# Two attention branches, a convolution branch and their norms: projections, norms, head scalings and four modulation products in another order

## The chip, the cores and the metric

The kernel runs on one core of one Trainium2 chip. The metric is the device time of one execution in microseconds (us); the median of three runs before the change is 1745.07 us, from 1744.42 to 1746.12. All data are float32.

## The reference

Two layers of a transformer block work on 256 latent tokens and 256 context tokens of width 1024. The first layer updates both token sets (four tiles of 128 rows), the second needs only the latent tokens' result (two tiles), though context tokens still give keys and values. Cut to what matters here:

```python
mod = silu(c) @ w_mod[l] + b_mod[l]            # 6 rows of 1024: sh1, sc1, g1, sh2, sc2, g2
h = rms_norm(x, norm1_g) * (1 + sc1) + sh1
cq, ckv, kpe, conv_in, gq, gk, gv, gates = split(h @ w_in)   # one projection, 8 parts

# multi-head latent attention (MLA), 8 heads of 64 + 32
q  = rms_norm(cq)  @ w_uq;   kv = rms_norm(ckv) @ w_ukv
q, k = per-head rms_norm with gains, rotary positions on the last 32
# conv branch
y = a * sigmoid(g);  y = depthwise_conv(y, 31 taps)
o_conv = silu(layer_norm(y)) @ conv_w_o
# grouped-query attention (GQA), 8 query heads and 2 key heads of 64
q_g, k_g = per-head rms_norm with gains, rotary positions

merged = sig(gates0)*(o_mla @ w_o) + sig(gates1)*o_conv + sig(gates2)*(o_gqa @ w_o)
x = x + g1 * (merged @ w_out)
x = x + g2 * moe(rms_norm(x) * (1 + sc2) + sh2)       # 16 experts, top 2
```

The rows sh1 to g2 of both layers come from twelve products, the modulation pairs: pair i yields 1024 of the 12 x 1024 values for the latent and the context vector together. Pairs 0 and 1 are wanted at once; pairs 6 and 7 are the second layer's sh1 and sc1, pairs 8 to 11 its other four.

## The kernel before, in words

The kernel is written engine by engine (one block each for SyncE's queue, TensorE, ScalarE, VectorE and GpSimd), and every engine runs its instructions in the order in which they are written. Semaphores tie them together. The eight banks of PSUM are handed out by `Banks`: `plan_layer` plans for each product which bank it gets and in what turn (`lo` is banks 0 to 3, `hi` 4 to 7); a writer waits until the last reader has freed the bank (`wait_free`), a reader until it is full.

Weights go through four SBUF slabs of 2 MB in a ring. `slabs(l)` gives the order; SyncE's queue loads slab n when the last product from slab n-4 is done.

One layer up to the experts is done in this order by TensorE (PE):

1. Projections of h, tile by tile: b1 and b2 (the conv input), b0 (latents of MLA), b4 and b3 (GQA's keys, values and queries), then g10, the first half of the conv branch's gate.
2. Transposes of the normalised latents (bank key `cT`) and of the conv output `cv` (`cvb`), then g11, the gate's second half.
3. Transposes of the layer-normalised conv output (`zT`, out of `ybuf`), then MLA's up-projections (`uq`, `ukv`).
4. The conv branch's output projection (`branch(1, ...)`, two halves of T tiles; T is 4 in the first layer and 2 in the second).
5. GQA, then MLA. An attention runs over units, one for each head and query tile, by `attn_order`. In step i of it stand the scores of unit i (`s`), the transposed softmax of unit i-2 (`pT`), and the product with the values of unit i-3 (`pv`); one step before a new head begins stand the transposes of its queries (`head`), and VectorE (DVE) copies these into `headT`, which the scores of that head need.

In the first layer one modulation pair stands in each GQA head (pairs 2 to 9) and in each of the first two MLA heads (10, 11): 64 rows of a matmul with two columns of weights, four additions on DVE, and DMAs by GpSimd (POOL) that store the result and fetch the bias of the pair after next.

DVE does in the projections' time the 31-tap convolution (L1316, L1319), then `cn` (norm of the latents), `statistics(parts_a)` and `gains(parts_a)` (norms and rotary positions of GQA's q and k and of kpe), the conv output's layer norm (L1420 to L1430), `statistics(parts_b)`, and then `gains(parts_b, t)` for each of four tiles, with the products of the conv branch with its gate (`conv_branch`, L1405) among them. `parts_b` are MLA's q and k, so only MLA needs `gains(parts_b)`. Tiles 0 and 1 are latent tokens and get rotary positions; tiles 2 and 3 don't. In the second layer tiles 2 and 3 have only keys.

ScalarE (ACT) takes the banks out: among others the roots for these norms (L962, L964, L979, L998), the sigmoids of the conv gate (`conv_gate`, L971), the copies of `cT` (L977), the silu into `zT` (L984) and MLA's up-projections (L874, L995, L996). A change of function family costs it a table load.

The helper lines are L547 (transposes), L553 (all other products of this part), L534 (modulation on PE), L1168 (its additions on DVE).

Of the kernel before, what the change touches and what calls it, by code (L numbers as in the profile page):

```python
# [13 lines left out]
P = 128  # L14
D, SEQ, CTX, DEPTH = 1024, 256, 256, 2
# [50 lines left out]
HEADP = 2  # L66

# [50 lines left out]
def backbone(nc, a, consts, out):  # L118
    with ExitStack() as ctx:
# [36 lines left out]
        headT = sb("headT", o, [2, 2, NT * P])  # L156
        htile = sb("htile", o, [2, D]); o += 2048
# [23 lines left out]
        colg = small("colg", [3])  # L181
        crows = small("crows", [CC])
# [51 lines left out]
        chosen = [(xg0[:], yg0[:]), (xg1[:], yg1[:]), (xg2[:], yg2[:]), (xg[:], yg[:])]  # L234
        ropt = sb("ropt", m0 + 4 * W_CQKV + 1024 + 2048 + 2048 + 256, [4, 256])
        kpe = sb("kpe", m0 + 4 * W_CQKV + 1024 + 2048 + 2048 + 1280, [NT, ROPE])
        stat = sb("stat", m0 + 4 * W_CQKV + 1024 + 2048 + 2048, [NT, 35])
# [33 lines left out]
        def slabs(l):  # L271
# [60 lines left out]
        def plan_layer(l):  # L332
# [19 lines left out]
            for t in range(T):  # L352
                bank.plan((l, "g", 1, 0, t), lo)
# [4 lines left out]
            for t in range(T):  # L358
                bank.plan((l, "g", 1, 1, t), lo)
# [44 lines left out]
        def attn_order(l, kind, scores_last=False):  # L404
# [106 lines left out]
        def _(pe):  # L511
# [15 lines left out]
            def modulation(i):  # L527

                key = (0, "mod", i)
                halves = [wait_slab(pe, -1 if i < HEADP else 0, f"m{i}{u}") for u in range(2)]  # L530
# [25 lines left out]
            for l in range(DEPTH):  # L556
# [37 lines left out]
                for t in range(T):  # L594
                    project("g10", t, HALF, key=(l, "g", 1, 0, t))
# [8 lines left out]
                for t in range(T):  # L604
                    project("g11", t, HALF, key=(l, "g", 1, 1, t))
                for t in range(T):
# [9 lines left out]
                for t in range(NT):  # L616
# [4 lines left out]
                    for hf in range(2):  # L621
                        product((l, "ukv", t, hf), [cT[:, 2, t * P:(t + 1) * P]], [ukv[:, hf * HALF:(hf + 1) * HALF]], HALF)

# [13 lines left out]
                for kind in ("gqa", "mla"):  # L637
# [3 lines left out]
                    for i, step in attn_order(l, kind):  # L641
# [9 lines left out]
                        if step == "mod":  # L651
                            modulation(i)
                            continue
# [209 lines left out]
        def _(act):  # L863
# [21 lines left out]
            for l in range(DEPTH):  # L885
# [94 lines left out]
                conv_gate(1)  # L980
                for c in range(4):
                    key = (l, "zT", c)
                    bank.wait_full(act, key)
# [885 lines left out]
```

## Time and profile before

| what | value |
|---|---|
| median of three runs | 1745.07 us (1744.42 to 1746.12) |
| profiled execution, its own time | 1749.7 us |
| span of that execution in the trace | 1747.9 us |
| PE busy | 1542.7 us, 88% |
| DVE busy | 612.3 us, 35% |
| ACT busy | 343.8 us, 20% |
| mean granted PE clock | 0.929 of full speed |
| PE waited for ACT's cT, in all | 11.1 us, 2 times, longest 9.8 |
| PE waited for DVE's headT, in all | 8.4 us, 4 times, longest 6.2 |

The profiled execution took 1749.7 us, 4.6 us (0.3%) more than the median; its span is 1747.9 us, so 1.8 us lie around it. An engine's busy time is summed over the span. PE counts as busy at both of its clock levels, 2.4 GHz (granted clock 1.0) and 1.2 GHz (0.5), so stretches at the lower level hide in the busy time. A row of the timeline gives the start, the length, engine, line, operation, tiles, the number of instructions merged into it, and in square brackets the idle time ahead of it with the instruction that ended it.

### The profile page before, as it was taken

To read this page: it belongs to the slowest core of one execution; us is meant where nothing else is said; L and a number is where in the kernel's file an instruction comes from. 1 tells how busy PE (TensorE), PEld (TensorE's weight loads), DVE (VectorE), ACT (ScalarE), POOL (GpSimd) and SP (SyncE) were. 2 spreads that over 40 slices of the span, in tenths; PEclk is the share of its full clock that TensorE was granted. 3 is DMA by queue.
4 is the path that set the end of the run, shared out by engine and by line. 5 is a ranking of instruction groups with operands and counts; after the bars stand their busy time and mean duration, and the time that the engine had idled before them with its cause. 6 is when DMAs were issued, how large, how long until landed. Compare 5 with 4: busy or idle time off the path is not lost.

```text
span 1747.9 us, 17567 instructions
## 1 busy us (share of the span) xinstructions
PE 1542.7 (88%) x6601; PEld 787.3 (45%) x6601; DVE 612.3 (35%) x1556; ACT 343.8 (20%) x716; POOL 109.4 (6%) x186
## 2 busy tenths in 40 slices
PE   2499979999999999839998884999899996899998
PEld 1246434566854444613343331464467444444343
DVE  0308977454611112411010003597543114212112
ACT  1112023233620001201111111214254011111111
POOL 3000000332000000120000011000000000000000
PEclk9799989899999999769999887999699996899999
DMA  9313112798710317519989988223200457499995
GB/s 335 137 51 124 48 49 97 253 362 312 282 43 18 127 63 274 198 55 397 341 318 400 396 333 298 97 83 140 96 1 32 144 193 275 170 386 392 397 392 211
DMA packets 155420, 363.56 MB, mean 208 GB/s; under 512 B 7072, under 2 KB 11552, under 8 KB 155344
## 3 DMA queue, kind: packets, MB, share of 16 engines
q1 hardware_dynamic: 139632, 318.69, 49.4%
q0 software_dynamic: 12400, 32.80, 5.1%
q10 hardware_dynamic: 3312, 11.03, 1.6%
q8 instruction: 52, 0.85, 0.2%
q14 instruction: 24, 0.20, 0.0%
HBM read 345.07 MB, written 17.42 MB: 207 GB/s over the span
## 4 chain that ended last, share of the span: by engine, by line
PE 37%; DVE 8%; DMA 7%; SPq 3%; issue 1%; ACT 0%; POOL 0%; DVEq 0%; POOLq 0%; ACTq 0%
PE bank L737 17%; PE bank L553 13%; DMA slab<-in_moe_w_up 6%; SPq L441 3%; DVE cv L1319 3%; PE bank L547 2%; PE bank L777 2%; PE bank L772 2%; PE bank L706 0%; DMA y_d<-yg 0%; DVE tmp L1364 0%; DMA yg<-y_d,rowY 0%; PE bank L829 0%; DVE hh L1659 0%; DVE stat L1365 0%
## 5 line engine op out<-in xcount | busy, mean ns | idle before, releaser
L553 PE MATMUL bank<-slab,hT 128*128 128x512 f32 (+2 forms) x1312 | 536.3, 567 | 4.6 <-ACT hT L874 3.1
L553 PEld LDWEIGHTS bank<-slab,hT 128*128 128x128 f32 x1312 | 249.7, 191 | 277.9 <-issue 268.3
L737 PE MATMUL bank<-slab,xgT 128*64 128x512 f32 x1216 | 284.8, 626 | 30.9 <-DMA slab<-in_moe_w_up 19.8
L737 PEld LDWEIGHTS bank<-slab,xgT 128*64 128x64 f32 x1216 | 101.7, 144 | 210.2 <-issue 210.2
L737 PE MATMUL bank<-slab,hhT 128*64 128x512 f32 x608 | 134.7, 595 | 1.4
L1319 DVE SCALAR_TENSOR_TENSOR cv<-ypad,convc,cv 128x512 f32<-128x512 f32 (+1 forms) x240 | 127.2, 616 | 0.0
L553 PE MATMUL bank<-headT 64*128 64x512 f32 (+3 forms) x192 | 98.2, 597 | 12.2 <-DVE headT L1456 8.4
L1481 DVE TENSOR_TENSOR tmp<-bank,sgt 128x512 f32<-128x512 f32 x24 | 16.6, 692 | 220.7 <-ACT sgt L1049 220.7
L737 PEld LDWEIGHTS bank<-slab,hhT 128*64 128x64 f32 x608 | 46.7, 137 | 76.5 <-issue 72.8
L1462 DVE TENSOR_REDUCE mxs<-bank 128x1 f32<-128x512 f32 (+1 forms) x96 | 57.6, 600 | 49.9 <-PE bank L553 48.4
L534 PE MATMUL bank<-slab,sT 128*2 128x256 f32 x768 | 50.3, 420 | 27.3 <-DMA slab<-in_w_mod 27.3
L1659 DVE TENSOR_TENSOR hh<-bank,sg 128x512 f32<-128x512 f32 x11 | 7.6, 692 | 186.4 <-PE bank L737 186.4
L874 ACT ACTIVATE probT<-bank 128x512 f32<-128x512 f32 (+1 forms) x96 | 50.4, 525 | 105.5 <-PE bank L547 105.5
L547 PE MATMUL bank<-cst,htile 128*128 128x128 f32 x112 | 19.8, 338 | 50.6 <-DVE htile L1267 50.6
L1026 ACT ACTIVATE prob<-bank,nmax 128x512 f32<-128x512 f32 (+1 forms) x96 | 58.9, 614 | 27.5 <-DVE nmax L1463 26.8
L547 PEld LDWEIGHTS bank<-cst,prob 128*128 128x128 f32 x320 | 39.2, 148 | 47.6 <-issue 46.0
L1049 ACT ACTIVATE sgt<-bank 128x512 f32<-128x512 f32 x24 | 14.3, 597 | 220.6 <-PE bank L553 220.6
L547 PE MATMUL bank<-cst,prob 128*128 128x128 f32 x320 | 56.2, 292 | 0.0
L777 PE MATMUL bank<-ynear,combT 128*128 128x512 f32 x80 | 39.1, 635 | 9.3 <-DVE ynear L1227 9.3
L553 PE MATMUL bank<-gkv,probT 128*128 128x64 f32 x320 | 45.9, 289 | 0.1
L1168 DVE TENSOR_TENSOR modq<-bank,biasq 2x256 f32<-2x256 f32 x48 | 20.2, 420 | 72.0 <-PE bank L534 71.6
L1216 DVE TENSOR_TENSOR hh<-bank,sg 128x512 f32<-128x512 f32 x8 | 5.5, 692 | 112.4 <-PE bank L737 112.4
(293 smaller groups left out, 1476.8 us busy)
## 6 DMA issues: line engine op xcount, KB each, us to landing
slab<-in_moe_w_gate SPq DMA_DIRECT2D x32, 2048.0 KB, 20.9
slab<-in_moe_w_up SPq DMA_DIRECT2D x32, 2048.0 KB, 19.6
slab<-in_moe_w_down SPq DMA_DIRECT2D x32, 2048.0 KB, 19.3
slab<-in_w_mod SPq DMA_DIRECT2D x24, 2048.0 KB, 11.1
slab<-in_w_in SPq DMA_DIRECT2D x18, 2048.0 KB, 7.9
y_d<-normg POOLq DMA_DIRECT2D x1, 8192.0 KB, 28.9
slab<-in_w_out SPq DMA_DIRECT2D x4, 2048.0 KB, 10.0
y_d<-yg ACTq DMA_DIRECT2D x11, 512.0 KB, 6.3
```

The lines of the kernel that those rows point to most:

```text
L441: sp.dma_start(dst, src).then_inc(m_in[slot], 16)
L534: mm = pe.matmul(pb(key)[32 * j:32 * j + 2, 0:QUAD], sT[:, k:2 * KC:KC], halves[j // 2][:, k, j % 2 * QUAD:(j % 2 + 1) * QUAD], start=k == ...
L547: mm = pe.transpose(pb(key)[0:n, c:c + k], src, ident[0:k, 0:k])
L553: mm = pe.matmul(pb(key)[0:rows, c:c + n], lhs[k], rhs[k], start=k == 0, stop=k == len(lhs) - 1)
L737: mm = pe.matmul(out[v * CAP:(v + 1) * CAP, :], lhs[:, k, v * CAP:(v + 1) * CAP], cols(slab[slots[v]], k), start=k == 0, stop=k == n - 1)
L772: mm = pe.matmul(X[hf][:, c * P:(c + 1) * P], htile[:, t, (4 * hf + c) * P:(4 * hf + c + 1) * P], pick[:, t, :], start=t == 0, stop=t == T ...
L777: return pe.matmul(SUMS[2 * t + hf][:], combT[:, t, :], ynear[:, hf * HALF:(hf + 1) * HALF], start=first, stop=True, skip_group_check=True)
L874: bank.read(act.activation(dst, src, ACT.Copy), key)
L1026: bank.read(act.activation(prob[:, i % 2, 0:n * P], pb(key)[:, 0:n * P], ACT.Exp, bias=nmax[:, i % 4:i % 4 + 1], scale=scale, accum_out=rs ...
L1168: ins = TT(modq[rows, i % 2, :], pb(key)[rows, 0:QUAD], biasq[rows, i % 2, :], ALU.add)
L1319: ins = STT(out=acc, in0=src, scalar=convc[:, c, w:w + 1], in1=acc, op0=ALU.mult, op1=ALU.add)
L1462: step(dve.reduce_max(mxs[:, i % 4:i % 4 + 1], pb(key)[:, 0:n * P], AX))
```

## The change

Seven edits, in the same places for both layers unless it says otherwise:

- PE: g11's projection follows g10's at once (bank plan and products); the `zT` transposes move behind MLA's up-projections.
- ACT: the roots at L962 and L964 move behind `conv_gate(0)`; then come `cT`'s copies, `conv_gate(1)`, and the roots for `stat` and `mv`. The silu into `zT` moves behind the copies of MLA's up-projections.
- DVE: the conv output's layer norm moves ahead of `gains(parts_a)`, right behind `statistics(parts_a)`.
- DVE: `conv_branch` is done in one piece behind `statistics(parts_b)`; `gains(parts_b, t)` leaves this place and goes into GQA, ahead of the `pv` step of the last unit of head t, for t = 0 to 3.
- Modulation: the first layer keeps pairs 2 to 7, one in each of GQA's first six heads; the second layer gets pairs 8 to 11 in its GQA's first four heads. Their slabs, bias loads and stores move with them. MLA has none.
- POOL starts the bias loads when `st` reaches 3 (behind `statistics(parts_b)`), not at the end of all gains.
- Buffers: the layer norm writes a tile of its own, `yln`, and `kpe`, `stat` and a rotary scratch tile `ropb` get other places, so that the new order overwrites nothing.

```diff
+MODS = (range(HEADP, NPAIR + 2), range(NPAIR + 2, DEPTH * NPAIR))
...
-            if l == 0:
-                for i in range(HEADP, DEPTH * NPAIR):
-                    for u in range(2):
-                        yield f"m{i}{u}", [(mod_cols(i, u), HALF)], (0, "mod", i)
+            for i in MODS[l]:
+                for u in range(2):
+                    yield f"m{i}{u}", [(mod_cols(i, u), HALF)], (l, "mod", i)
...
-                if l == 0 and i % QT[l] == 1 and i < len(U):
-                    pair = HEADP + (0 if kind == "gqa" else H) + i // QT[l]
-                    if pair < DEPTH * NPAIR:
-                        yield pair, "mod"
+                if kind == "gqa" and i % QT[l] == 1 and i // QT[l] < len(MODS[l]):
+                    yield MODS[l][i // QT[l]], "mod"
...
-                for t in range(T):
-                    project("g10", t, HALF, key=(l, "g", 1, 0, t))
+                for hf in range(2):
+                    for t in range(T):
+                        project(f"g1{hf}", t, HALF, key=(l, "g", 1, hf, t))
...
-                for t in range(T):
-                    project("g11", t, HALF, key=(l, "g", 1, 1, t))
-                for t in range(T):
-                    bank.wait_read(pe, (l, "cvb", t))
-                for c in range(4):
-                    transposes((l, "zT", c), [(ybuf[:, t, c * P:(c + 1) * P], t * P) for t in range(T)])
...
+                for t in range(T):
+                    bank.wait_read(pe, (l, "cvb", t))
+                for c in range(4):
+                    transposes((l, "zT", c), [(yln[:, t, c * P:(c + 1) * P], t * P) for t in range(T)])
...
-                act.wait_ge(s["csq"], 3)
-                act.activation(cstat[:], cstat[:], ACT.Sqrt).then_inc(s["csq"], 1)
-                act.wait_ge(s["st"], 1)
-                act.activation(stat[:, :, 0:HEAD_A], stat[:, :, 0:HEAD_A], ACT.Sqrt).then_inc(s["st"], 1)
...
                 conv_gate(0)
+                act.wait_ge(s["csq"], 3)
+                act.activation(cstat[:], cstat[:], ACT.Sqrt).then_inc(s["csq"], 1)
...
+                conv_gate(1)
+                act.wait_ge(s["st"], 1)
+                act.activation(stat[:, :, 0:HEAD_A], stat[:, :, 0:HEAD_A], ACT.Sqrt).then_inc(s["st"], 1)
...
+                conv_branch(0, range(T))
+                conv_branch(1, range(T))
                 dve.wait_ge(s["st"], 4)
                 step(dve.reciprocal(stat[:, :, HEAD_A:35], stat[:, :, HEAD_A:35]))
-                for t in range(NT):
-                    gains(parts_b, t)
-                    if t < T:
-                        conv_branch(0, [t])
-                dve.sem_inc(s["nrm"], 1)
-                conv_branch(1, range(T))
+                dve.wait_ge(s["nrm"], 2)
...
                         elif stage == "pv":
+                            if kind == "gqa" and i % T == T - 1 and i // T < NT:
+                                gains(parts_b, i // T)
+                            if kind == "gqa" and i == NT * T:
+                                dve.sem_inc(s["nrm"], 1)
```

What stands in a row on ACT in the first layer, behind the copies of GQA's queries. Before (`cstat` and `stat` are the roots for the latents' and GQA's norms, `merged` the sigmoids of the conv gate, `cT` the latents' transposes, `mv` the layer norm's root, `zT` the silu):

```order
L962 ACTIVATE cstat<-cstat 128x8
L964 ACTIVATE stat<-stat 128x4x11
L971 ACT_TABLE_LOAD
L971 ACTIVATE merged<-bank 128x512 x4
L977 ACTIVATE cT<-bank,colg 128x512 x3
L979 ACT_TABLE_LOAD
L979 ACTIVATE mv<-mv 128x4
L971 ACT_TABLE_LOAD
L971 ACTIVATE merged<-bank 128x512 x4
L984 ACT_TABLE_LOAD
L984 ACTIVATE zT<-bank,convc 128x512 x4
```

Of the change, the same stretch:

```order
L966 ACTIVATE merged<-bank 128x512 x4
L969 ACT_TABLE_LOAD
L969 ACTIVATE cstat<-cstat 128x8
L974 ACTIVATE cT<-bank,colg 128x512 x3
L966 ACT_TABLE_LOAD
L966 ACTIVATE merged<-bank 128x512 x4
L977 ACT_TABLE_LOAD
L977 ACTIVATE stat<-stat 128x4x11
L980 ACTIVATE mv<-mv 128x4
L874 ACTIVATE q_tm<-bank 128x512
```

The copies of `cT` no longer stand behind the root for `stat`, and the silu has left the stretch; it now stands behind the last `v_tm` copy.

PE in the first layer, from g10's products on (`slab,hT` are g10 and g11, `cst,ybuf` and `cst,yln` the `zT` transposes, `slab,cT` MLA's up-projections, `slab,zT` the conv branch's output). Before:

```order
L553 MATMUL bank<-slab_50,hT 128x512 x32
L547 MATMUL bank<-cst,cqkv 128x128 x12
L547 MATMUL bank<-cst,cv 128x128 x16
L553 MATMUL bank<-slab_51,hT 128x512 x32
L547 MATMUL bank<-cst,ybuf 128x128 x16
L553 MATMUL bank<-slab_52,cT 128x512 x2
```

Of the change, the same place and, behind the dots, its end:

```order
L553 MATMUL bank<-slab_50,hT 128x512 x32
L553 MATMUL bank<-slab_51,hT 128x512 x32
L547 MATMUL bank<-cst,cqkv 128x128 x12
L547 MATMUL bank<-cst,cv 128x128 x16
L553 MATMUL bank<-slab_52,cT 128x512 x2
...
L547 MATMUL bank<-cst,yln 128x128 x16
L553 MATMUL bank<-slab_49,zT 128x512 x32
```

g11 now stands ahead of the transposes, and nothing stands any more between the `zT` transposes and the product that reads `zT`.

DVE in the first layer's GQA, from the scores of the third unit of a head on (`mxs` and `nmax` are the softmax's maximum, `rinv` and `o_tm` the division by its sum in `pv`, `headT` the copy of the next head's queries). Before:

```order
L1462 TENSOR_REDUCE mxs<-bank 128x1
L1463 TENSOR_SCALAR nmax<-mxs 128x1
L1466 RECIPROCAL rinv<-rsum 128x1
L1470 TENSOR_SCALAR o_tm<-bank,rinv 128x64
L1456 COPY headT<-bank 64x512
```

Of the change, in the first layer's GQA at the tile that follows the two with rotary positions:

```order
L1457 TENSOR_REDUCE mxs<-bank 128x1
L1458 TENSOR_SCALAR nmax<-mxs 128x1
L1372 TENSOR_TENSOR kfull<-kfull,stat 128x8x64
L1372 TENSOR_TENSOR q_tm<-q_tm,stat 128x8x64
L1372 TENSOR_TENSOR q_tm<-q_tm,stat 128x8x32
L1374 TENSOR_TENSOR kfull<-kfull,qkg 128x8x64
L1374 TENSOR_TENSOR q_tm<-q_tm,qkg 128x8x64
L1374 TENSOR_TENSOR q_tm<-q_tm,qkg 128x8x32
L1465 RECIPROCAL rinv<-rsum 128x1
L1469 TENSOR_SCALAR o_tm<-bank,rinv 128x64
L1451 COPY headT<-bank 64x512
```

Six instructions stand ahead of the copy of the next head's queries, and at the two tiles with rotary positions twelve.

## Rows read from the trace of the kernel before

**Rows 1.** Timeline, PE, first layer, from the conv transposes to GQA's first scores

```profile
234.03 2.82 PE L547 MATMUL bank<-cst,cv 128*128 128x128 f32 x12 [9.76 <-ACT cT L977]
236.65 27.79 PE L553 MATMUL bank<-slab,hT 128*128 128x512 f32 x64
264.27 1.91 PE L547 MATMUL bank<-cst,ybuf 128*128 128x128 f32 x16
266.02 17.35 PE L553 MATMUL bank<-slab,cT 128*128 128x512 f32 x48
283.21 20.76 PE L553 MATMUL bank<-slab,zT 128*128 128x512 f32 x48
...
313.38 1.09 PE L553 MATMUL bank<-headT 64*128 64x512 f32 x2 [0.73 <-DVE headT L1456]
```

**Rows 2.** Timeline, ACT, first layer: table load and silu into zT

```profile
265.09 1.28 ACT L984 ACT_TABLE_LOAD   x1
266.38 2.79 ACT L984 ACTIVATE zT<-bank,convc 128x512 f32<-128x512 f32 x4
```

**Rows 3.** Timeline, DVE, first layer, norms and gains

```profile
230.52 0.29 DVE L1373 TENSOR_TENSOR gkv<-gkv,stat 128x128 f32<-128x128 f32 x1
...
247.05 2.50 DVE L1420 BATCH_NORM_STATS2 bnst<-bank 128x6 f32<-128x512 f32 x4 [0.15 <-DVE gq L1375]
...
271.38 0.69 DVE L1364 TENSOR_TENSOR tmp<-kfull 128x512 f32<-128x512 f32 x1 [17.76 <-ACT v_tm L996]
...
275.67 0.69 DVE L1364 TENSOR_TENSOR tmp<-kfull 128x512 f32<-128x512 f32 x1 [0.78 <-ACT v_tm L996]
...
289.24 0.69 DVE L1373 TENSOR_TENSOR kfull<-kfull,stat 128x512 f32<-128x512 f32 x1
...
294.03 0.69 DVE L1405 TENSOR_TENSOR merged<-bank,merged 128x512 f32<-128x512 f32 x1
...
303.95 0.68 DVE L1373 TENSOR_TENSOR kfull<-kfull,stat 128x512 f32<-128x512 f32 x1
...
307.27 2.48 DVE L1405 TENSOR_TENSOR merged<-bank,merged 128x512 f32<-128x512 f32 x4
```

**Rows 4.** Timeline, PE, first layer's GQA: a new head's scores, a modulation product

```profile
352.32 1.12 PE L553 MATMUL bank<-headT 64*128 64x512 f32 x2
...
354.59 3.64 PE L534 MATMUL bank<-slab,sT 128*2 128x256 f32 x64
```

**Rows 5.** Timeline, DVE, the same head: ahead of its queries' copy

```profile
350.17 0.15 DVE L1466 RECIPROCAL rinv<-rsum 128x1 f32<-128x1 f32 x1
...
350.56 0.67 DVE L1456 COPY headT<-bank 64x512 f32<-64x512 f32 x1
```

**Rows 6.** Stretches, PE: bounds, length, busy (instructions), granted clock, DMA share, GB/s

```profile
321.00:322.50 1.50, 0.59 (x2) 0.93 1.06 411
331.50:333.00 1.50, 1.50 (x24) 0.66 0.00 0
1270.00:1272.00 2.00, 2.00 (x10) 0.70 0.00 0
```

**Rows 7.** Timeline, PE, second layer, from the latents' transposes to GQA's first scores

```profile
1191.15 1.04 PE L547 MATMUL bank<-cst,cqkv 128*128 128x128 f32 x8
...
1194.44 13.90 PE L553 MATMUL bank<-slab,hT 128*128 128x512 f32 x32
...
1243.33 2.07 PE L553 MATMUL bank<-headT 64*128 64x512 f32 x2 [6.22 <-DVE headT L1456]
```

**Rows 8.** Timeline, DVE, second layer, norms and gains

```profile
1191.63 0.29 DVE L1373 TENSOR_TENSOR gkv<-gkv,stat 128x128 f32<-128x128 f32 x1
...
1205.74 1.30 DVE L1420 BATCH_NORM_STATS2 bnst<-bank 128x6 f32<-128x512 f32 x2
...
1215.88 0.69 DVE L1364 TENSOR_TENSOR tmp<-kfull 128x512 f32<-128x512 f32 x1 [6.36 <-ACT v_tm L996]
...
1227.01 0.75 DVE L1436 RECIPROCAL stat<-stat 128x96 f32<-128x96 f32 x1 [0.35 <-ACT stat L998]
```

More of the change, by code:

```diff
@@ L181, in backbone @@
         colg = small("colg", [3])
+        crows_at = o
         crows = small("crows", [CC])
@@ L525, in _, with modulation @@
             pe.transpose(ps[7][:, 0:2 * KC], crow[0:2 * KC, :], ident[0:2 * KC, 0:2 * KC]).then_inc(c_full, 1)
-            def modulation(i):
-                key = (0, "mod", i)
-                halves = [wait_slab(pe, -1 if i < HEADP else 0, f"m{i}{u}") for u in range(2)]
+            def modulation(i, l=0):
+                key = (l, "mod", i)
+                halves = [wait_slab(pe, -1 if i < HEADP else l, f"m{i}{u}") for u in range(2)]
                 bank.wait_free(pe, key)
@@ L593, in _ @@
                     project("b3", t, GH * GD)
-                for t in range(T):
-                    project("g10", t, HALF, key=(l, "g", 1, 0, t))
+                for hf in range(2):
+                    for t in range(T):
+                        project(f"g1{hf}", t, HALF, key=(l, "g", 1, hf, t))
                 pe.wait_ge(s["cn"], 1)
@@ L622, in _ @@
                         product((l, "ukv", t, hf), [cT[:, 2, t * P:(t + 1) * P]], [ukv[:, hf * HALF:(hf + 1) * HALF]], HALF)
+                for t in range(T):
+                    bank.wait_read(pe, (l, "cvb", t))
+                for c in range(4):
+                    transposes((l, "zT", c), [(yln[:, t, c * P:(c + 1) * P], t * P) for t in range(T)])
                 def branch(b, hf, t):
@@ L651, in _ @@
                         if step == "mod":
-                            modulation(i)
+                            modulation(i, l)
                             continue
@@ L996, in _ @@
                         bank.read(act.activation(v_tm[:, t, 4 * hf * VD:4 * (hf + 1) * VD].rearrange("p (h d) -> p h d", h=4), kv[:, :, NOPE:NOPE + VD], ACT.Copy), key)
+                for c in range(4):
+                    key = (l, "zT", c)
+                    bank.wait_full(act, key)
+                    bank.read(act.activation(zT[:, c, 0:T * P], pb(key)[:, 0:T * P], ACT.Silu, scale=convc[:, c, CW + 1:CW + 2],
+                                             bias=convc[:, c, CW + 2:CW + 3]), key)
                 act.wait_ge(s["st"], 3)
@@ L1035, in _ @@
                         copy_of(key, dst[:, c, 0:T * P], pb(key)[:, 0:T * P])
-                if l == 0:
-                    for k in range(2):
-                        act.wait_ge(mod_out[DEPTH - 1][NPAIR - 2 + k], 64)
+                for i in MODS[l][-2:]:
+                    act.wait_ge(mod_out[i // NPAIR][i % NPAIR], 64)
                 i, used = 0, []
@@ L1388, in gains @@
                                   .to_broadcast([P, hs, 2, f]) for k in range(2))
-                        tt = [ropt[:, k, 0:hs * 2 * f].rearrange("p (h a f) -> p h a f", a=2, f=f) for k in range(4)]
+                        tt = [(ropb if parts is parts_b else ropt)[:, k, 0:hs * 2 * f].rearrange("p (h a f) -> p h a f", a=2, f=f) for k in range(4)]
                         TT(tt[0], x1, cs, ALU.mult)
@@ L1410, in _ @@
                 TS(stat[:, :, 10:HEAD_A], stat[:, :, 10:HEAD_A], 1.0 / ROPE, EPS, ALU.mult, ALU.add).then_inc(s["st"], 1)
-                dve.wait_ge(s["st"], 2)
-                step(dve.reciprocal(stat[:, :, 0:HEAD_A], stat[:, :, 0:HEAD_A]))
-                for t in range(NT):
-                    gains(parts_a, t)
-                dve.sem_inc(s["nrm"], 1)
                 for t in range(T):
@@ L1429, in _ @@
                     key = (l, "cvb", t)
-                    bank.read(TS(ybuf[:, t, :], pb(key)[:], mv[:, t, 0:1], mv[:, t, 1:2], ALU.subtract, ALU.mult), key)
+                    bank.read(TS(yln[:, t, :], pb(key)[:], mv[:, t, 0:1], mv[:, t, 1:2], ALU.subtract, ALU.mult), key)
+                dve.wait_ge(s["st"], 2)
+                step(dve.reciprocal(stat[:, :, 0:HEAD_A], stat[:, :, 0:HEAD_A]))
+                for t in range(NT):
+                    gains(parts_a, t)
+                dve.sem_inc(s["nrm"], 1)
                 statistics(parts_b)
@@ L1450, in _ @@
                         if stage == "mod":
-                            modulation(i)
+                            modulation(i, l)
                             continue
```

40 lines of the change are left out of this document (16 added, 24 removed).

## The prediction

> **What bounds the kernel now.** PE is busy for 88% of the span, so I read PE's own waits first, to see where it stands idle in the stretch that is reordered, then the timeline of PE with its idle times in brackets, then ACT and DVE at the same moments, and last the granted clock in narrow stretches. Four things are to be seen. In the first layer PE stands 9.76 us ahead of the conv transposes, because ACT has the copies of the latents behind a root that waits for DVE [rows 1]. In the second layer it stands 6.22 us ahead of GQA's first scores, because DVE does its last gains first [rows 7]. In GQA PE is nearly full: a new head's scores start at 352.32 and take 1.12, and its modulation product fills 3.64 from 354.59 on [rows 4]. And PE's clock falls even after a short wait: in the stretch from 321.0 it was busy 0.59 of 1.50 us, and the mean of that stretch is already 0.93 [rows 6]; it is back at full level only around 332. In the second layer it is low at 1243.33, where the first scores take 2.07 instead of 1.12 [rows 4, 7], and returns in the stretch at 1270 [rows 6]: some 28 us at half speed.
>
> **First layer, up to GQA.** Removed: the wait of 9.76, and about 1.2 that the transposes behind it lost at low clock (12 took 2.82) [rows 1]. PE runs g11 (27.8) behind g10, and has the conv transposes done at about 253. Added:
> - A wait of about 0.9, since MLA's up-projections need banks that the gate's second sigmoids free behind `cT` and a table load of 1.28 [rows 2]. The up-projections (17.35) then end at about 271.3.
> - The `zT` transposes (1.91) have nothing behind them that could hide the silu. ACT has its last `v_tm` copy at about 272.2, then the table load of 1.28 and 2.79 of silu [rows 2], to 276.3. PE waits 3.2.
> - DVE gets to `conv_branch` later. It waits for the conv transposes (253), does the layer norm (6.6, from 247.05 to 253.62, which is 271.38 less 17.76 [rows 3]) and a little more for its root: 260.7. Then 0.4 for the reciprocal, `gains(parts_a)`, 16.5 (230.52 to 247.05): 277.6. Then `statistics(parts_b)` at 3.5 a tile (275.67 less 271.38 and 0.78), 14.3 in all: 292. PE has filled all four banks with the branch's first half (13.8, two thirds of the 20.76 in [rows 1]) at 290 and waits 2.9. The second half ends at 306.7; then the last of the conv products, a reciprocal (0.75 in [rows 8]) and the copy of 0.67 [rows 5] put the first scores at 308.9, where they were at 313.38 [rows 1].
>
> So this part gives **-4.5**. ACT's root for the latents now stands behind four sigmoids, and DVE's whole chain behind that root: it waits some 6 us in this layer and 11 in the other. That costs nothing while the conv transposes come later still (253, and 1207 below); if g11 were not in front, it would be paid.
>
> **First layer, gains between the heads.** Before, they ran from 289.24 on beside the conv branch's products and cost PE next to nothing. One tile takes 4.8 with rotary positions (289.24 to 294.03) and 3.3 without (303.95 to 307.27) [rows 3]. They slide in at 350.17, and the copy of the next head's queries is behind them [rows 5]. That copy ended at 351.23; now it ends at 356.0, and PE wants it at 352.32 [rows 4]. PE can do the third unit's rest and the fourth's scores meanwhile; this is in the 352.32 already. So PE waits **3.7** in heads 0 and 1, and 2.2 in heads 2 and 3. The modulation product that comes next gives DVE 3.64 to catch up, so nothing adds up from head to head.
>
> Then the clock. A stretch with 0.9 us idle in it was enough at 322 [rows 6]; 3.7 is more. From there to 354.59, 2.27 us of work take twice as long, and the modulation product runs about 3 us at half level before the clock is back (in [rows 6] it returned in the middle of such a product, at 332): 1.5 more. Together 3.7. Bounds: no fall, 3.7 a head; a fall, 7.5. The idle is nearer to those that brought a fall, so 7.5 for the two heads with rotary positions, **+15.0**. For the other two the wait is 2.2 or, with a fall, 6.0; I take the middle, 4.1: **+8.2**.
>
> The Trainium skill (TensorE: Matmul & The Clock Gate, section HAM oscillation) describes a loop in which PE is throttled anew in every round because each has a wait in it. [...]
>
> **Four pairs leave the first layer**: 4 x 3.64 = **-14.6** [rows 4], PE being full around them. Their slabs leave SyncE's queue there too, so gate and output weights come earlier; nothing waited for them.
>
> **Second layer.** g11 (13.90) and 16 transposes follow g10 at 1191.15 [rows 7]: conv transposes done at 1207. The layer norm takes 3.8 (1205.74 to 1209.52, which is 1215.88 less 6.36), its root comes 2 later behind the sigmoids: 1212.8. A reciprocal and gains (14.1, from 1191.63 to 1205.74): 1227.3. Statistics take 10.3 (1215.88 to 1227.01 less 0.8 of waiting): 1237.6 [rows 8]. Then four conv products of 0.62 [rows 3], a reciprocal of 0.75 [rows 8], the copy: GQA's first scores at about 1241.3, **-2.0**. PE itself is ready at about 1239.4: its silu wait is there too, but ends inside DVE's delay.
>
> GQA then carries four modulation products, **+14.6**, and gains of 12.4 us in all. A head has two units, and its modulation product stands between the `pv` that waits for the gains and the scores that need the next queries: 1.1 + 0.5 + 0.9 + 3.64 + 0.4 of PE's work cover 4.8 + 0.4 of DVE's. No wait. The clock: low for 28 us before, which costs about 12 (half of it, less the first softmax that is waited for anyway). Now a modulation product comes right behind the first scores and lifts it in about 3 us; 2.5 lost. **-9.5**; ends 0 (it stays low as before) and -12 (it never falls).
>
> **Sum**: -4.5 - 14.6 + 15.0 + 8.2 - 2.0 + 14.6 - 9.5 = **+7.2**. The profiled execution (1749.7, 4.6 above the median) would become 1756.9, the median of 1745.07 us about **1752**.
>
> **Rivals.**
> - The clock holds in the first layer's heads. Against it stands 322, for it that a modulation product follows within 2.3 us. Then the heads cost 7.4 + 4.4, and the sum is -4.5 - 14.6 + 11.8 + 3.1 = -4.2: 1741, faster. With no fall in the second layer either, 1738. It decides by whether the pauses of 2.2 and 3.7 us keep the clock at 1.00.
> - In between: the clock falls in heads 0 and 1 but is back within the scores, or PE is slow already when the gains run and the pause shrinks. Each head costs some 2 less: 8 off, -1: 1744, no difference.
> - The clock falls in all four heads, as in the section named above; as a mechanism of this kernel, each pause of 2.2 is followed by 3.7 of slow work as well. +3.8: 1756.
> - The second layer keeps its low clock and runs the modulation products in it. The saving of 9.5 is gone, and each product takes up to 7.3: +24: 1776. Against it, such a product brought the clock back at 332 [rows 6].
> - Loads: a pair is 4.2 MB, at 411 GB/s [rows 6] 10.2 us, and a head of the second layer is about 8.8 long (an estimate: two units of about 2.5, made of 1.1 for the scores [rows 4], 0.5 and 0.9, with 0.2 for a head's transposes, and 3.64). Two pairs are loaded ahead, so the third and the fourth could wait 1 to 3 us in all. Part of the range.
> - The change does not do what it says: the order of the instructions shows that it does.
>
> **How the numbers follow.** Forecast 0.34, all four heads 0.14, second layer low 0.05: slower, 0.53. Clock holds 0.25 (faster), in between 0.22 (same). About 0.2% (3.5 us) is what a measurement can tell from no change: faster 0.25, same 0.22, slower 0.53. Range 1738 (no fall anywhere) to 1763 (falls in all heads, loads wait, half of the second layer's saving missing); only the low second layer and 0.1 or so of the rest lie outside.
>
> **What would show it.** PE's wait for `cT` gone (right), a wait of about 3 for `zT` in both layers and of about 3 for `merged` in the first; in heads 0 to 3 of the first GQA waits for `headT` of 3.7, 3.7, 2.2, 2.2, with a granted clock of 0.5 behind them; the second GQA without waits, its clock back by about 1247. I am wrong if the clock stays at 1.00 in the first GQA, or if the second GQA's low stretch is as long as before.

## The result, and the profile after

The change makes the kernel slower: median 1763.51 us (1761.49 to 1767.22), beside 1745.59 us for the kernel before, ratio 1.0086 (95% interval 1.0046 to 1.0126). The forecast was 1752, so the direction was right and the size was not: +7.2 was worked out, and the two profiled executions lie 17.5 apart (spans of 1747.9 and 1765.4 us). The measured median is 0.5 us above the forecast range's upper end. Some executions take about 25 us longer than the others of their kernel: the profiled one with all ten pairs put back, so only its first layer is read below, and three of 17 of the kernel before in one round, which puts three ratios below (0.9861, 0.9864 and 0.9933) 0.3% lower than the medians would.

| us, profiled executions | before | after | difference | forecast |
|---|---|---|---|---|
| first layer's first scores | 313.38 | 310.75 | -2.6 | -4.5 |
| its GQA, first scores to the transposes of `o_tm` | 101.3 | 116.4 | +15.1 | |
| its MLA, to the same place | 72.1 | 64.3 | -7.8 | |
| first layer's attention done | 486.82 | 491.52 | +4.7 | +4.1 |
| second layer's first scores | 1243.33 | 1246.64 | +3.3 | +2.1 |
| its GQA | 55.1 | 68.4 | +13.3 | +5.1 |
| span | 1747.9 | 1765.4 | +17.5 | +7.2 |

The first layer's sum came out nearly as forecast, in part because misses of opposite sign met there. The large miss is the second layer's GQA.

PE's timeline of the kernel after, first layer, answers to [rows 1]:

```profile
252.26 1.91 PE L547 MATMUL bank<-cst,cv 128*128 128x128 f32 x16
255.49 17.42 PE L553 MATMUL bank<-slab,cT 128*128 128x512 f32 x48 [1.31 <-ACT merged L966]
272.75 1.91 PE L547 MATMUL bank<-cst,yln 128*128 128x128 f32 x16
278.07 30.45 PE L553 MATMUL bank<-slab,zT 128*128 128x512 f32 x64 [3.41 <-ACT zT L995]
```

The wait of 9.76 for `cT` is gone, and 1.31 and 3.41 stand in its place. The branch's 64 instructions take 30.45 with no wait among them, where at full clock they took 27.63 in the last variant below: behind the silu's pause the clock fell (stretches below), which by chance cost as much as the wait for `merged` that I had forecast.

Its GQA, the same view, answers to [rows 4]: scores with a pause ahead of them, and the modulation products:

```profile
340.07 2.07 PE L553 MATMUL bank<-headT 64*128 64x512 f32 x2 [3.68 <-DVE headT L1451]
342.08 0.69 PE L547 MATMUL bank<-cst,prob 128*128 128x128 f32 x2
342.56 1.81 PE L553 MATMUL bank<-gkv,probT 128*128 128x64 f32 x8
344.29 5.67 PE L534 MATMUL bank<-slab,sT 128*2 128x256 f32 x64
...
376.82 2.07 PE L553 MATMUL bank<-headT 64*128 64x512 f32 x2 [2.20 <-DVE headT L1451]
381.04 4.37 PE L534 MATMUL bank<-slab,sT 128*2 128x256 f32 x64
393.60 2.07 PE L553 MATMUL bank<-headT 64*128 64x512 f32 x2 [2.22 <-DVE headT L1451]
397.82 4.51 PE L534 MATMUL bank<-slab,sT 128*2 128x256 f32 x64
```

The scores behind each pause take 2.07 instead of 1.12: half speed, also behind the pauses of 2.2. On DVE, the same place answers to [rows 5]; the last three rotary instructions, then the copy that PE waits for:

```profile
338.10 0.28 DVE L1392 TENSOR_TENSOR ropb<-q_tm,cst 128x128 f32<-128x128 f32 x1
338.42 0.29 DVE L1393 TENSOR_TENSOR q_tm<-ropb 128x128 f32<-128x128 f32 x1
338.63 0.28 DVE L1394 TENSOR_TENSOR q_tm<-ropb 128x128 f32<-128x128 f32 x1
338.95 0.17 DVE L1465 RECIPROCAL rinv<-rsum 128x1 f32<-128x1 f32 x1
339.15 0.28 DVE L1469 TENSOR_SCALAR o_tm<-bank,rinv 128x64 f32<-128x64 f32 x1
339.35 0.67 DVE L1451 COPY headT<-bank 64x512 f32<-64x512 f32 x1
```

Stretches of PE, as [rows 6] (bounds, length, busy, granted clock, DMA share, GB/s): behind the silu, behind a pause of 3.7, behind one of 2.2:

```profile
278.00:280.00 2.00, 1.93 (x3) 0.50 1.02 383
282.00:286.00 4.00, 4.00 (x8) 0.80 0.02 4
...
343.00:345.00 2.00, 2.00 (x15) 0.50 0.10 36
347.00:349.00 2.00, 2.00 (x32) 0.64 0.00 0
...
378.00:380.00 2.00, 2.00 (x8) 0.50 1.06 382
382.00:384.00 2.00, 2.00 (x40) 0.85 0.00 1
```

PE in the second layer's GQA, its timeline, answers to [rows 7]:

```profile
1246.64 1.12 PE L553 MATMUL bank<-headT 64*128 64x512 f32 x2 [1.31 <-DVE headT L1451]
1248.03 3.64 PE L534 MATMUL bank<-slab,sT 128*2 128x256 f32 x64
1254.31 3.64 PE L534 MATMUL bank<-slab,sT 128*2 128x256 f32 x64
1266.31 5.33 PE L534 MATMUL bank<-slab,sT 128*2 128x256 f32 x64 [3.18 <-issue]
1281.74 6.27 PE L534 MATMUL bank<-slab,sT 128*2 128x256 f32 x64 [4.48 <-DVE headT L1451]
```

The first scores take 1.12, where [rows 7] has 2.07. But the third pair's product waits 3.18 and the fourth's 4.48, and both start at low clock. "Issue" means that the profile shows no releaser. The fourth product's releaser is DVE's copy; DVE's timeline ahead of it ends so:

```profile
1280.46 0.28 DVE L1394 TENSOR_TENSOR q_tm<-ropb 128x128 f32<-128x128 f32 x1
1280.78 0.16 DVE L1465 RECIPROCAL rinv<-rsum 128x1 f32<-128x1 f32 x1
1280.98 0.28 DVE L1469 TENSOR_SCALAR o_tm<-bank,rinv 128x64 f32<-128x64 f32 x1
1281.18 0.41 DVE L1451 COPY headT<-bank 64x256 f32<-64x256 f32 x1
```

A modulation product shares banks 0 and 1 with the heads' transposes. Ahead of the fourth stand the transposes of head 4, which begins a new group and so fills both banks, queries and keys. The product needs the bank of the queries that DVE has not yet copied, since gains stand ahead of the copy.

### The profile page after: what moved, and what is told of

It reads as the page before. It is cut to its first block, busy times and chain, and to the rows that moved or that the text cites. A ratio compares the mean times of both kernels' runs of the same rounds, so it can differ in the third digit from the quotient of the medians.

```text
span 1765.4 us, 17576 instructions
## 1 busy us (share of the span) xinstructions
PE 1543.4 (87%) x6601; PEld 784.6 (44%) x6601; DVE 612.1 (35%) x1556; ACT 342.1 (19%) x714; POOL 108.9 (6%) x186
## 4 chain that ended last, share of the span: by engine, by line
PE 40%; DMA 8%; SPq 4%; DVE 3%; issue 1%; ACT 0%; POOL 0%; DVEq 0%; POOLq 0%; ACTq 0%
PE bank L553 17%; PE bank L737 16%; DMA slab<-in_moe_w_up 7%; SPq L441 4%; PE bank L547 2%; PE bank L777 1%; PE bank L772 1%; PE bank L534 1%; PE bank L706 0%; DMA y_d<-yg 0%; DMA yg<-y_d,rowY 0%; PE bank L829 0%; DVE hh L1658 0%; PE bank L846 0%; DMA xg<-h_d,cur 0%
## 5 line engine op out<-in xcount | busy, mean ns | idle before, releaser
L737 PEld LDWEIGHTS bank<-slab,xgT 128*64 128x64 f32 x1216 | 101.3, 144 | 211.6 <-issue 211.6
L534 PE MATMUL bank<-slab,sT 128*2 128x256 f32 x768 | 56.5, 459 | 37.2 <-DMA slab<-in_w_mod 29.6
L1658 DVE TENSOR_TENSOR hh<-bank,sg 128x512 f32<-128x512 f32 x11 | 7.6, 692 | 186.2 <-PE bank L737 186.2
L534 PEld LDWEIGHTS bank<-slab,sT 128*2 128x2 f32 x768 | 21.4, 98 | 69.2 <-issue 56.9
L553 PE MATMUL bank<-slab,zT 128*128 128x512 f32 x96 | 46.1, 644 | 6.8 <-ACT zT L995 6.8
L1682 POOL DMA_DIRECT2D biasq<-in_b_mod x48 | 24.8, 524 | 360.3 <-DVE stat L1432 359.4
```

The lines of the kernel that those rows point to most:

```text
L534: mm = pe.matmul(pb(key)[32 * j:32 * j + 2, 0:QUAD], sT[:, k:2 * KC:KC], halves[j // 2][:, k, j % 2 * QUAD:(j % 2 + 1) * QUAD], start=k == ...
L553: mm = pe.matmul(pb(key)[0:rows, c:c + n], lhs[k], rhs[k], start=k == 0, stop=k == len(lhs) - 1)
L737: mm = pe.matmul(out[v * CAP:(v + 1) * CAP, :], lhs[:, k, v * CAP:(v + 1) * CAP], cols(slab[slots[v]], k), start=k == 0, stop=k == n - 1)
L1682: pool.dma_start(dst, row.to_broadcast([dst.shape[0], row.shape[-1]])).then_inc(done, 16)
```

## The experiments

All are made from the changed kernel unless it says otherwise. Times are medians; a ratio is to the kernel before on the same chip. Its medians there were 1747.29 beside the first four experiments, 1745.95 beside those with the gains later in the first layer, the lighter loads, the later products and the spaced pairs, 1745.89 beside the next three, and 1749.83 beside the last, so differences of 2 or 3 us between variants of different groups mean little.

**Gains put back in one piece ahead of the attention.**

```diff
+                for t in range(NT):
+                    gains(parts_b, t)
+                    if t < T:
+                        conv_branch(0, [t])
...
-                                gains(parts_b, i // T)
```

> The changed kernel, with gains(parts_b) back in one piece between statistics(parts_b) and the attention; everything else stays changed. Theory (the gains between the heads cost PE pauses, and each pause costs clock as well): the four pauses for headT in the first GQA are gone and its modulation products take 3.64 again, which gives back 21.9 us (GQA and MLA of the first layer grew by 7.3 although 14.6 left). In return DVE reaches the second half of the conv branch some 19 us of gains later: the last bank is freed at about 312.6, the first scores come at about 317.5 instead of 310.75. First layer -15. Second layer: first scores 12 us later, but the slabs of the third pair are there by then and no gains stand ahead of the copy for the fifth head, so the waits of 3.2 and 4.5 and their slow products (4.3) go: 0 to +2. In all about 1749 to 1751. Rival (pauses are harmless, the clock falls anyway in these light heads): only 11.8 come back in the first layer and 6.8 are paid at its start: 1759 or more.

Measured: 1753.28, ratio 1.0036 (1.0024 to 1.0048). The first layer's attention ends at 470.74, 20.8 earlier than in the changed kernel (forecast: 15), with all products at 3.64. In the second layer the first scores wait 14.32; the fourth pair waits 0.21, but the third still 3.23. PE's timeline, first and second layer:

```profile
326.08 0.67 PE L553 MATMUL bank<-headT 64*128 64x256 f32 x2 [1.36 <-ACT prob L1026]
330.36 3.64 PE L534 MATMUL bank<-slab,sT 128*2 128x256 f32 x64
...
1260.26 5.32 PE L534 MATMUL bank<-slab,sT 128*2 128x256 f32 x64 [3.23 <-issue]
1271.40 3.64 PE L534 MATMUL bank<-slab,sT 128*2 128x256 f32 x64 [0.21 <-DVE headT L1455]
```

So the third pair's wait has nothing to do with gains, and having the earlier loads done did not help: its own slabs are requested only when the first pair's product frees the ring.

The first two rows explain part of the surprise in the first layer. A pause of 1.35 to 1.37 for the first softmax is in every kernel here. In the kernel before and in the changed one the clock fell behind it (0.50 from 322.5 to 331.5 and from 322 to 328); here it stayed at 1.00 from 320 to 334, and so it did with both parts put back. That is worth some 3 us. Why the same pause brings a fall in one kernel and none in another stays open.

**All ten pairs put back into the first layer.**

```diff
-MODS = (range(HEADP, NPAIR + 2), range(NPAIR + 2, DEPTH * NPAIR))
+MODS = (range(HEADP, DEPTH * NPAIR), range(0))
```

> The changed kernel, with all ten modulation pairs in the first layer as before the change (eight in GQA, two in MLA); gains stay between the heads. Theory (the two unforeseen pauses of the second GQA, 3.2 and 4.5 us, belong to the moved pairs): the first layer grows by 14.6; the second loses 14.6 and with it 7.7 of waits and 4.3 of slow products. But its heads then have 5.2 us of PE work against 7.7 of DVE work where a tile has rotary positions, so two pauses of 2.5 come and the clock may stay low for long, up to 12. In all 1754 to 1766, no wait for a slab of w_mod in the second layer, the fourth head without a pause of 4.5. Rival (the moved pairs only took their 14.6 along): both pauses are still there, time as the changed kernel, 1763.

Measured: 1766.12, ratio 1.0101 (1.0083 to 1.0118). The first layer's GQA takes 124.5, with the same pauses. With gains between the heads, moving the pairs is worth 2 or 3 us, too close to call from two ratios whose intervals overlap, so this run does not decide between the expectation and its rival.

**Both put back**, which leaves the new order of projections, roots and layer norm.

> The changed kernel with both put back: gains in one piece ahead of the attention and all ten pairs in the first layer. What is left of the change is the order of projections, roots and the layer norm. Theory: by itself this order is a loss, because DVE's chain starts later and only the gains' move shortened it: first layer's first scores at about 317.5 where the kernel before has 313.38 (+4), second layer's +10 and at low clock as before. In all about +14 against the kernel before, 1759. Rival (the new order of projections is a gain of its own, as the 9.8 us wait is gone): 1741 to 1745.

Measured: 1783.5, ratio 1.0206 (1.0188 to 1.0225), 24 more than expected. The first scores of the first layer come at 317.69, as expected. The second layer's wait 14.28, and then its whole GQA runs at half clock. Stretches of PE in this kernel:

```profile
1251.00:1261.00 10.00, 10.00 (x18) 0.50 0.00 0
1261.00:1281.00 20.00, 20.00 (x64) 0.50 0.00 1
1281.00:1301.00 20.00, 20.00 (x64) 0.50 0.00 1
1301.00:1321.00 20.00, 20.00 (x65) 0.50 0.00 0
...
1335.00:1340.00 5.00, 4.21 (x21) 1.00 0.00 0
```

GQA takes 78.4 where 41.7 would do (below), without a wait: a fall in this work can last as long as the work does. The kernel before was in the same state for 28 us [rows 6, 7] and left it.

**Gains behind the next head's copy, in both layers.**

```diff
-                            if kind == "gqa" and i % T == T - 1 and i // T < NT:
-                                gains(parts_b, i // T)
+                            if kind == "gqa" and i % T == 0 and 1 <= i // T <= NT:
+                                gains(parts_b, i // T - 1)
```

> The changed kernel with each tile's gains two instructions groups later: behind the copy of the next head's queries and the first maximum that follows, ahead of the pv of the next head's first unit instead of the pv of this head's last. Theory (what costs is that the copy for the next head, and in the second layer the bank of the fourth pair, stands behind the gains): PE has some 8 us of work until it needs the next maximum, because the modulation product stands between, so the pauses of 3.7, 3.7, 2.2, 2.2 and their low clock go (-21), and so does the wait of 4.5 with its slow product in the second layer (-7). The wait of the third pair, which I put down to its slab, stays at about 3. In all about 1735, faster than both kernels. Rival (DVE is simply full there, so the pauses only move from headT to the softmax): waits for prob of 2 to 4 us in each head, 1755 to 1763.

Measured: 1761.6, ratio 1.0082 (1.0065 to 1.0098). The first layer did as expected: attention done at 467.86, 23.7 earlier. The second lost it again. PE's timeline and stretches there:

```profile
1254.95 6.39 PE L534 MATMUL bank<-slab,sT 128*2 128x256 f32 x64 [4.12 <-DVE headT L1451]
...
1269.59 1.08 PE L553 MATMUL bank<-gkv,probT 128*128 128x64 f32 x8 [1.43 <-DVE o_tm L1469]
1271.18 2.04 PE L553 MATMUL bank<-headT 64*128 64x512 f32 x2 [0.52 <-ACT prob L1026]
```

```profile
1261.00:1271.00 10.00, 8.24 (x52) 0.99 0.88 316
1272.00:1290.00 18.00, 18.00 (x58) 0.50 0.09 36
1290.00:1307.00 17.00, 16.57 (x64) 0.50 0.00 1
```

The fourth pair's bank still waits for gains, now those of the unit before, and two short pauses behind the last modulation product put the clock down for all that is left of GQA, which takes 87.0.

**The same in the first layer only.**

> The gains behind the copy of the next head's queries in the first layer only; the second layer as in the changed kernel. Theory: the variant with the gains later in both layers was 23.7 us ahead at the end of the first layer's attention and lost nearly all of it in the second layer, where two pauses of 1.4 and 0.5 us behind the last modulation product let the clock fall to half and it stayed there for 42 us. With the second layer's old placement that does not come: 1763.5 - 23.7 = 1740, faster than both kernels. Rival (what was saved in the first layer only moves to the second, because something there, such as a load, is due at a fixed time): 1760.

Measured: 1740.44, ratio 0.9959 (0.9943 to 0.9975). Attention done at 467.86 again, the second layer's GQA 68.3 with waits of 3.09 and 4.48 as in the changed kernel. The saving stays, within 1 us (23.1 of 23.7).

**An eighth of the weights for the third and fourth pair of the second layer.**

```diff
+                    if l == 1 and name[0:2] == "m1":
+                        dst, ap = dst[:, :, 0:w // 8], ap[:, :, 0:w // 8]
```

> The changed kernel, whose loads for the second layer's third and fourth modulation pair fetch only an eighth of each slab; the rest of the slab keeps old weights, so part of these two pairs' values is computed from wrong numbers. Theory: the third pair's wait of 3.2 us is for its slab (in three kernels it starts 14.6 to 14.8 us after the first pair's product ends, whenever that is), the fourth pair's wait of 4.5 is for its bank, behind the copy that follows the gains. Then the first wait goes with its slow product (3.2 + 1.7 = -4.9) and the second stays at 4.5: about 1759. Rival (both waits come from DVE or from the bank): no change, 1763. Second rival (both come from the loads): both waits go, -12, 1752.

Measured: 1758.38, ratio 1.0063 (1.0043 to 1.0083). In its PE timeline:

```profile
1262.45 3.64 PE L536 MATMUL bank<-slab,sT 128*2 128x256 f32 x64
1276.78 5.00 PE L536 MATMUL bank<-slab,sT 128*2 128x256 f32 x64 [5.08 <-DVE headT L1453]
```

The third pair no longer waits, the fourth does: the first wait is the load's, the second the bank's. The variant leaves out seven eighths of the two pairs' weights and serves only to tell the waits apart.

**Second layer's products one unit later.**

> The changed kernel with each modulation product of the second layer one unit later (steps 2, 4, 6, 8 of its GQA instead of 1, 3, 5, 7), so it no longer stands right behind the transposes of a new head. Theory: the fourth pair's bank is long free, the wait of 4.5 and the 2.6 of its slow product go; the third pair's slab still needs 14.7 us from the first product's end, so its wait stays at about 3. But DVE has only 5.4 us of PE work over its 5.7 between the maximum ahead of the gains and the next queries: waits under 1. About 1756. Rival (the fourth pair waits for its slab too, since the third pair's loads went before): the wait stays, 1763. Another way to fail: the first scores are no longer followed by a modulation product at once, and the clock falls there and stays low as in the kernel with the pairs in the first layer: 1770 or more.

Measured: 1761.83, ratio 1.0074 (1.0052 to 1.0096); against the changed kernel that is unclear, while the profile has GQA at 63.0, 5.4 shorter. Third wait 1.67, fourth 2.95. The third still starts 14.7 behind the first product's end. The fourth's did not fall under 1: I had left out DVE's own additions for the third pair (1.72), which stand ahead of the maximum and the gains.

**Pairs in every second head of the second layer**, gains in the same heads; first layer as in the variant at 1740.

> As the one before, and in the second layer the four pairs stand in every second head of GQA (0, 2, 4, 6) and the gains in the same heads' units, so that each tile's gains are followed by a modulation product, two pairs are 14 us apart and none shares a step with the transposes of a key head. Theory: neither the slab (10.9 us of load for a pair) nor the bank is waited for; the waits of 3.2 and 4.5 and the slow products (4.3) go: 1740 - 12 = 1728. Rival (light heads without a modulation product between them let the clock fall and stay low, as it did for 28 us in the kernel before and for 70 to 78 where no pair was in the second layer): up to 20 more, 1748. The granted clock between 1250 and 1320 decides.

Measured: 1735.0, ratio 0.9928 (0.9912 to 0.9944). Both waits are gone, but a pause of 1.17 for the softmax behind the first pair brings the clock to 0.50 between 1230 and 1239. No gains stand ahead of that pause on DVE; the product that stood in head 1 is gone. GQA 62.3.

**Pairs in heads 0, 1, 4, 6; long gains in heads 2 and 4.**

```diff
+                heads = (range(6), (0, 1, 4, 6))[l]
...
+                            if kind == "gqa" and l == 1 and i % T == T - 1 and 1 <= h <= NT:
+                                gains(parts_b, (2, 0, 3, 1)[h - 1])
```

> As the variant with spaced pairs, but the second layer's pairs stand in heads 0, 1, 4 and 6, and the two tiles with rotary positions get their gains in heads 2 and 4, the short ones in heads 1 and 3. In the variant before, PE waited 1.17 us for the softmax behind the first pair, and the granted clock was 0.50 from 1230 to about 1239, until the second pair's product. Theory: with a product in head 1 too, as in the changed kernel, that pause and that fall are not there: about 5 us less, 1730, clock 1.00 from 1220 to 1280. Rival (two heads in a row without a modulation product let the clock fall there instead, and it stays low until the third pair): 1735 or a few us more.

Measured: 1727.47, ratio 0.9861 (0.9801 to 0.992), faster than both kernels. Stretches of PE in its second GQA:

```profile
1219.00:1229.00 10.00, 9.89 (x122) 1.00 0.90 321
1230.00:1246.00 16.00, 16.00 (x100) 1.00 1.06 385
1246.00:1260.00 14.00, 14.00 (x127) 1.00 0.77 278
1260.00:1275.00 15.00, 14.91 (x141) 1.00 0.87 320
```

The clock holds with two heads in a row without a modulation product: light work kept it where no pause stood in it. GQA takes 56.3, of it 14.6 for four products, so 41.7 for the attention itself.

**And the silu ahead of the last tile's up-projections.**

> As the one before, and the zT transposes stand ahead of the last tile's up-projections on PE, the silu ahead of the last tile's copies on ACT, in both layers. Theory: the last tile's products cover the silu and its table load, PE's two waits for zT of 3.4 go; but in the first layer PE then waits for DVE's conv_branch instead (its statistics end at 292.8), and in the second DVE's chain sets GQA's start anyway, so only 1.5 to 2 of the 6.8 us come back: 1728. Rival (the whole 6.8 comes back): 1723.

Measured: 1726.92, ratio 0.9864 (0.9804 to 0.9924), not to be told from the one above. The waits for `zT` shrank from 6.8 to 1.7, but PE then waited 5.20 for `merged` in the first layer and 4.11 for `headT` in the second, with low clock behind it. DVE's chain is what is late there.

**The kernel before with nothing but the pairs moved.**

> The kernel before with nothing but the modulation's part of the change: pairs 8 to 11 in the second layer's first four GQA heads, projections, norms and gains as before. Theory: first layer -14.6; the second layer's GQA took 55.1 us from its first scores to its end in the kernel before, of it some 10 through 28 us at half clock, and 64.8 where only the gains were put back; so +9.7, of it 3.2 for the third pair's slab. In all -5, 1741. Then the new order of projections and norms, taken by itself, is what costs: the kernel with only the gains put back has 1753, 12 more. Rival (the clock stays low as in the kernel before although the products are there): +14.6 and the loss on slow products, 1760.

Measured: 1739.4, ratio 0.9933 (0.9894 to 0.9972). The first layer ends 15.3 earlier, the second GQA takes 63.5, 8.4 more, in spite of a wait of 3.61 for the third pair. PE's timeline there:

```profile
1226.11 2.07 PE L551 MATMUL bank<-headT 64*128 64x512 f32 x2 [6.23 <-DVE headT L1453]
1228.67 4.42 PE L532 MATMUL bank<-slab,sT 128*2 128x256 f32 x64
1235.74 3.64 PE L532 MATMUL bank<-slab,sT 128*2 128x256 f32 x64
```

The clock is down after the 6.23, and one modulation product brings it back.

**The best variant with the old order of projections, roots and layer norm.**

> As the variant with pairs in heads 0, 1, 4 and 6, but projections, roots and the conv output's layer norm stand in the order of the kernel before; the moved gains and pairs stay. Theory: with the gains out of the way, the order before has only its 9.8 us wait for cT in the first layer, and there PE's own work sets the first scores (they come at about 312.7, 2.4 later than in the variant it is made from); in the second layer its wait of 6.2 at the first scores was all gains, so they come some 4 us earlier relative to what precedes them. Together about -2 against 1727: 1725 to 1727, so the new order of projections brings nothing. Rival (the new order is what makes the moved gains pay): 1735 or more.

Measured: 1728.17, ratio 0.9875 (0.9854 to 0.9897), not to be told from the new order. The old order has the wait of 9.77 for `cT` and its first scores at 313.71, 3.4 later, and gets part of that back in the second layer.

Side by side (GQA from its first scores to its end; the first layer's has eight pairs in the first and fourth row, six in the others):

| kernel | first GQA | second GQA | median |
|---|---|---|---|
| before | 101.3 | 55.1 | 1745.6 |
| only pairs moved | 93.8 | 63.5 | 1739.4 |
| changed, gains put back | 88.9 | 64.8 | 1753.3 |
| changed, gains and pairs put back | 96.5 | 78.4 | 1783.5 |
| changed | 116.4 | 68.4 | 1763.5 |
| gains later, first layer | 92.1 | 68.3 | 1740.4 |
| gains later, both layers | 92.3 | 87.0 | 1761.6 |
| pairs in heads 0, 1, 4, 6 | 92.1 | 56.3 | 1727.5 |

## Why the prediction was right in direction and too small

**First layer, start: forecast -4.5, measured -2.6.** The two ACT waits came where they were put (1.31 for 0.9, 3.41 for 3.2), but conv transposes ended at 254.2 and not 253, and each wait was a little longer; together 1.8. The wait of 2.9 for `merged` did not come. The silu's pause brought a fall that I had not counted, PE worked slower until 284 and came later to the place where it would have waited for DVE. Where the silu came earlier and no pause stood there, it waited 5.20 for `merged`.

**Gains between the heads: forecast +23.2, measured +24.3** (GQA of 116.4 beside 92.1 with the gains behind the copy; beside the 88.9 with the gains put back it is 27.5, of which 3.2 are the fall behind the first softmax pause, which has nothing to do with gains). The sum is near, the split was off. Pauses of 3.68, 3.68, 2.20 and 2.22 came as worked out, but heads 2 and 3 cost some 5 each and not the middle value of 4.1, since all four fell. Heads 0 and 1 cost some 7.7 and 6.5 for 7.5 (by the distances between the ends of the modulation products, beside those of that kernel). The rival with a fall in all heads came true; its price of 6.0 for a short pause was 1 too high. In the Trainium skill (TensorE: Matmul & The Clock Gate, section HAM oscillation) a loop with a wait of some 3 to 5 us for a transfer in each round is throttled anew in each. This trace shows 0.50 behind each of the four pauses, the two of 3.68 and also the shorter ones of 2.20 and 2.22.

**Four pairs out of the first layer: forecast -14.6.** Alone it gave -15.3. In the changed kernel it is -17.0 by difference: -7.8 in MLA, and -9.2 in GQA (101.3 beside 92.1), of which 1.6 are a smaller loss behind the first softmax pause than the kernel before had. The first layer's attention is +4.7 (-2.6 + 24.3 - 17.0) for a forecast of +4.1; the three misses of +1.9, +1.1 and -2.4 nearly cancel, which is luck.

**Second layer, up to the first scores: forecast -2.0 on top of what the first layer brought, measured -1.9** (+3.3, less 5.2 by which the latents' transposes are late beside g11's 13.90).

**Second layer's GQA: forecast +5.1, measured +13.3; here is the step that failed.** I wrote "No wait", since a modulation product stands between the late `pv` and the scores that need the new queries. That is true of the scores: none of them waits there. It is not true of the product itself, which shares its banks with the queries: for the fourth pair the 3.64 stand behind the wait and cannot cover it. And the loads, for which the sum had nothing and the range 1 to 3, cost the third pair 3.18 plus a slow product: in the six kernels where the third pair waits with full slabs it starts 14.6 to 15.1 us behind the first product's end. The two waits are 7.7, the slow products behind them 4.3 (5.33 and 6.27 for 3.64 each), 12.0 together. Against this stands the clock's share, forecast -9.5 and measured -13.4 (55.1 less the 41.7 of an attention without pauses), also mis-sized, but towards a faster kernel. 14.6 + 12.0 - 13.4 is 13.2; measured were 13.3.

The remaining 1.4 (0.5 between the layers, 0.9 behind the second attention) I did not trace.

What the change is worth in parts depends on the company, as the experiments show. Moving pairs is worth 6 alone and 30 with the new projections and the gains in front, where it ends a half-speed GQA. The new order of projections costs 14 with the gains in front (1753.3 beside 1739.4), nearly all of it in the second layer, where the first scores wait 14.32 instead of 6.23; with the gains gone from there it costs nothing that can be measured. And the gains' place in the first layer, ahead of one copy instead of behind it, costs 23 (1763.5 beside 1740.4).

## What to carry to other kernels

When work is moved into a loop of another engine, put it behind what the bound engine waits for next, and then read every resource that the covering work itself needs: bank, slab, ring. Cover that shares a bank with the thing that is late is no cover. And where the bound engine's work is light, first look for the pauses in it: here those of 2.2 to 3.7 us cost about twice their length, and those of 1.17 us and of 1.43 with 0.52 us several times theirs, since only light work followed.

## What the hardware showed beyond what I expected

- How long a fall lasts depended on what came next. Behind a fall, one modulation product (64 matmuls of 256 columns) ran 0.7 to 2.8 us longer and the clock was back. In GQA without such a product the clock stayed at 0.50 for 28 us (before), at least 35 us (gains later in both layers), and 78 us with no wait in it (gains and pairs put back).
- The same light work kept 1.00 from 1230 to 1246 and in the rest of that GQA once no pause stood in it.
- Short pauses were enough to bring the clock down: 2.20 in the first layer, 1.17 in the second, and 1.43 with 0.52 close behind. They did not always do it: the 1.36 of the first softmax did in some kernels and not in others, and the second layer's first scores took 1.12, full speed, behind a pause of 1.31.
